# Low weight parts streamed in halves of 256 KB, their product moved to the last of three

### What is the reference?

```python
h = h + hybrid_mixer(rmsnorm(h, norm1_g), w_in, ..., w_out)   # z = xn @ w_in; mLSTM heads, GLA heads; y @ w_out
h = h + hierarchical_moe(rmsnorm(h, norm2_g), ...)            # top-1 group of 4, top-2 experts of its 8
return rmsnorm(h, final_norm_g)[:, N_META:]

# the part that this change acts on
z = (xn @ w_in).astype(F32)          # xn: 2064 x 1024, w_in: 1024 x 3608
qk_m, v_m, o_m, ig, fg, q_g, k_g, v_g, gate_g, code_g = jnp.split(z, IN_SPLITS...)
```

### Which lines change?

Each entry of 512 KB is loaded as two transfers of 256 KB, one per row block, with a pair of signals for each half (loaded, used) in place of one for the slot. TensorE waits for a half just ahead of the product that reads it. In each row block the product with the low weights now stands last, but for the last row block of a group, where the product that closes the accumulation stays last. Each half is given back after its own product. The store of the entries and the size of the ring are as they were.

```diff
-        ring_loaded = [sem(f"ring_loaded{i}") for i in range(RING_W)]
-        ring_used = [sem(f"ring_used{i}") for i in range(RING_W)]
+        ring_loaded = [[sem(f"ring_loaded{slot}_{i}") for i in range(2)] for slot in range(RING_W)]
+        ring_used = [[sem(f"ring_used{slot}_{i}") for i in range(2)] for slot in range(RING_W)]
...
             def load_split(m, e):
-                slot, i = e % RING_W, e // RING_W
-                sp.wait_ge(ring_used[slot], m * PER_SLOT + i)
-                sp.dma_start(ring[:, slot, :].bitcast(F32), t["w_split"][e]).then_inc(ring_loaded[slot], 16)
+                slot = e % RING_W
+                for i in range(2):
+                    half = slice(i * W, (i + 1) * W)
+                    sp.wait_ge(ring_used[slot][i], m * PER_SLOT + e // RING_W)
+                    sp.dma_start(ring[:, slot, half].bitcast(F32), t["w_split"][e][:, half]).then_inc(ring_loaded[slot][i], 16)
...
                     if isinstance(m, int) and m == 0:
                         pe.wait_ge(lo_done, e + 1)
-                    else:
-                        pe.wait_ge(ring_loaded[e % RING_W], m * (16 * PER_SLOT) + 16 * (e // RING_W + 1 - PER_SLOT))
...
                         nc.tensor.matmul(dst, xhi[:, k, :], hi_w(g, pos, i), start=first, stop=False)
-                        mm = nc.tensor.matmul(dst, xhi[:, k, :], lo_w(g, pos, i), start=False, stop=False)
-                        if i == 1:
-                            mm.then_inc(ring_used[e % RING_W], 1)
-                        mm = nc.tensor.matmul(dst, xlo[:, k, :], hi_w(g, pos, i), start=False, stop=last)
-                return mm
+                        if not last:
+                            nc.tensor.matmul(dst, xlo[:, k, :], hi_w(g, pos, i), start=False, stop=False)
+                        if not (isinstance(m, int) and m == 0):
+                            pe.wait_ge(ring_loaded[e % RING_W][i], m * (16 * PER_SLOT) + 16 * (e // RING_W + 1 - PER_SLOT))
+                        nc.tensor.matmul(dst, xhi[:, k, :], lo_w(g, pos, i), start=False,
+                                         stop=False).then_inc(ring_used[e % RING_W][i], 1)
+                        if last:
+                            mm = nc.tensor.matmul(dst, xlo[:, k, :], hi_w(g, pos, i), start=False, stop=True)
+                if 3 in places:
+                    return mm
...
-                        v.wait_ge(ring_used[e % RING_W], e // RING_W)
+                        for i in range(2):
+                            v.wait_ge(ring_used[e % RING_W][i], e // RING_W)
```

### Where does the old version spend its time?

One profiled execution on the slowest core, in us unless ns is written; L12 is line 12 of the kernel. 1 busy time (PEld: TensorE's weight loads), 2 busy tenths in 40 slices (PEclk: granted clock), 3 DMA queues, 4 the chain that ended last, 5 costly groups with the idle time before them and its releaser, 6 DMA issues. The chain is left out here.

```text
span 1998.6 us, 29281 instructions
## 1 busy us (share of the span) xinstructions
PE 1810.6 (91%) x9504; PEld 1448.7 (72%) x9505; DVE 974.2 (49%) x2731; ACT 631.1 (32%) x1129; POOL 277.2 (14%) x414
## 2 busy tenths in 40 slices
PE   5699999999999999999996799984999999999990
PEld 4477777877778877778876688864777777777760
DVE  4636665666665666655666456654121221221224
ACT  5634443434443344433345322211011111111113
POOL 4000000000000000000002300012122222222225
PEclk8899999999999999999997899985999999999995
DMA  8887777677877777767775244327699877887739
GB/s 311 342 273 266 276 263 244 238 267 256 292 244 249 243 271 275 267 237 249 257 252 210 97 149 167 148 95 318 232 355 313 298 237 243 254 273 214 226 84 346
DMA packets 131048, 491.22 MB, mean 246 GB/s; under 512 B 17898, under 2 KB 20276, under 8 KB 118724
## 3 DMA queue, kind: packets, MB, share of 16 engines
q1 hardware_dynamic: 111860, 421.95, 58.5%
q0 software_dynamic: 14400, 51.52, 10.4%
q10 hardware_dynamic: 4752, 17.30, 2.3%
HBM read 416.14 MB, written 74.58 MB: 246 GB/s over the span
## 5 line engine op out<-in xcount | busy, mean ns | idle before, releaser
L725 PE MATMUL bank<-w_in_hi,x_hi 128*128 128x512 f32 x952 | 403.5, 424 | 40.8 <-DVE w_ring L1013 19.0
L729 PE MATMUL bank<-w_in_hi,x_lo 128*128 128x512 f32 x952 | 379.7, 399 | 0.0
L726 PE MATMUL bank<-w_ring,x_hi 128*128 128x512 f32 x952 | 379.5, 399 | 0.0
L1832 PE MATMUL bank<-region 128*128 x1536 | 342.6, 382 | 2.6 <-DVE region L1951 2.1
L1832 PEld LDWEIGHTS bank<-region 128*128 128x128 f32 x1536 | 293.9, 191 | 63.2 <-issue 25.2
L725 PEld LDWEIGHTS bank<-w_in_hi,x_hi 128*128 128x128 f32 x952 | 181.2, 190 | 113.2 <-DMA w_ring<-w_split_dram 40.3
L729 PEld LDWEIGHTS bank<-w_in_hi,x_lo 128*128 128x128 f32 x952 | 181.0, 190 | 43.6
L726 PEld LDWEIGHTS bank<-w_ring,x_hi 128*128 128x128 f32 x952 | 181.8, 191 | 33.0
L1861 PE MATMUL bank<-region,hidT 128*128 x376 | 173.7, 605 | 0.0
L1959 DVE TENSOR_TENSOR hid<-silu_gate,bank 128x256 f32<-128x256 f32 x48 | 20.2, 421 | 312.5 <-ACT silu_gate L1772 312.5
L446 POOL TENSOR_TENSOR rs<-ms,mhalf 128x8 f32<-128x8 f32 x17 | 28.0, 1647 | 736.2 <-DVE ms L1230 736.2
(11 more groups left out here) (303 smaller groups left out, 2701.7 us busy)
## 6 DMA issues: line engine op xcount, KB each, us to landing
w_ring<-w_split_dram SPq DMA_DIRECT2D x448, 512.0 KB, 4.5
region<-w_gate SPq DMA_DIRECT2D x32, 1024.0 KB, 5.0
region<-w_up SPq DMA_DIRECT2D x32, 1024.0 KB, 7.2
region<-w_down SPq DMA_DIRECT2D x32, 1024.0 KB, 11.8
w_split_dram<-w_ring SPq DMA_DIRECT2D x28, 512.0 KB, 8.0
yT_dram<-conv_tanh ACTq DMA_DIRECT2D x17, 512.0 KB, 5.4
x_in<-x ACTq DMA_DIRECT2D x16, 512.0 KB, 6.4
yT<-yT_dram SPq DMA_DIRECT2D x16, 512.0 KB, 4.6
```

Of the source, the lines that this page charges most:

```text
L725: nc.tensor.matmul(dst, xhi[:, k, :], hi_w(g, pos, i), start=first, stop=False)
L726: mm = nc.tensor.matmul(dst, xhi[:, k, :], lo_w(g, pos, i), start=False, stop=False)
L729: mm = nc.tensor.matmul(dst, xlo[:, k, :], hi_w(g, pos, i), start=False, stop=last)
L1832: mm = nc.tensor.matmul(bank[2 + p][:, i * D_EXPERT:(i + 1) * D_EXPERT], xT[p][:, k, :], w, start=(k == 0), stop=(k == KT - 1))
```

### How long did it take before?

| | |
|---|---|
| median of three runs | 2000.72 us (2000.07 to 2005.41) |
| the profiled execution | 2000.41 us, span 1998.6 us |
| TensorE busy in the span | 1810.6 us (91%) |
| VectorE, ScalarE busy | 974.2 us (49%), 631.1 us (32%) |
| mean DMA rate | 246 GB/s |
| from 400 to 800 us: TensorE busy, DMA share, rate | 388.13 us of 400, 0.75, 262 GB/s |

### What was predicted before the run?

The prediction took TensorE in the mixer as the bound, losing about 31 us to waits for the ring's transfers. Half of that saved gave 2000.7 - 15.5, so 1985 us, in a range of 1970 to 2003.

### What happened to the run time?

| | before | after |
|---|---|---|
| median of six runs | 2002.7 us (2000.07 to 2005.41) | 1969.39 us (1967.4 to 1970.95) |
| span of the profiled execution | 1998.6 us | 1966.3 us |
| first to last start of the `c_split` products, chunk 0 to chunk 16 | 114.7 to 1079.4: 964.7 us | 113.3 to 1048.0: 934.7 us |

The `c_split` products are small ones of every chunk (L852 before, L857 after) that the change leaves alone, so the time between them is the length of the mixer's stage.

A forecast was written before the change was run, and what follows sets the result against it.

The forecast's parts named there:

- TensorE sets the pace, and the ring's waits are its loss: Mixer: TensorE busy 388.13 of 400 us; first weight loads wait 38.1 us for ring transfers, costing about 31 us.
- The time for a refill grows from 4.4 to 5.3 us, against 4.5 us to land: Mixer's ring: each half given back and wanted at the same product, 0.9 us more for refill; latency waits should go.
- In a run of projections slack only postpones the wait, for want of bandwidth, so I take half of the 31 us: Mixer's projection runs: demand some 375 GB/s against the queue's 346, so only 15.5 us counted as saved.
- the half: Share of the ring waits' 31 us cost in the mixer taken as saved: 15.5 us.
- If a byte in 2 KB packets costs a tenth more, the kernel is slower, 2007 us: Ring transfers: 315 GB/s instead of 346 adds 22 us where 15.5 are saved; slower had chance 0.15.

### Why was the prediction right in its mechanism and counted only half of the gain?

**The main cause.** The ring's round trip was too short for its transfers, and the change gives it more time by giving back and awaiting each half apart. Six kernels, each a small edit from the one above it, show it (medians):

| kernel | products between give-back and wait, of 24 | time |
|---|---|---|
| before | 19 | 2002.7 us |
| 256 KB transfers, but given back and awaited together | 19 | 2001.72 us |
| each half given back after its own low product | first half 22, second 19 | 1988.53 us |
| each half also awaited at its own row block | 22 | 1972.29 us |
| each half awaited just ahead of its low product | 23 | 1969.73 us |
| and the low product last: the changed kernel | 23 | 1969.39 us |

Giving back apart is worth 13.2 us and awaiting apart 16.2 us. The wait one product later is worth 2.6 us by the medians, but 1.3 us when each is taken against the kernel before in its own comparison (which took 2002.7, 2001.75 and 2002.97 us in the three): its sign is likely and its size open. The size of the transfers (ratio 1.0, interval [0.9988, 1.0012]) and, once each half has its own signals, the order of the products (0.3 us) are worth nothing that can be measured beside these.

**"TensorE sets the pace, and the ring's waits are its loss": right.** From 150 to 1250 us the weight load's waits for the ring fell from 38.1 us to 2.6 us, no other wait grew by as much as 1 us there, and the stretch from the first to the last `c_split` product, a small one that every chunk has, fell from 964.7 to 934.7 us. These 30.0 us are most of the 33.3 us; in the profiled executions, 32.3 us apart, 1.4 us more lie ahead of that stretch and 0.9 us behind it. The prediction had put the waits' cost at 31 us, by 0.70 us lost for 0.85 recorded in one of them.

**"The time for a refill grows from 4.4 to 5.3 us, against 4.5 us to land": right, and enough.** One product more (0.23 us) gave 12 us, in a kernel that kept entries of 512 KB and moved the low product last (1989.82 us, 20 products, 21 for every fourth entry); three more gave 22.7 us, with entries of 512 KB and both low products at an entry's end (1979.04 us, 22 products). The gain per product shrinks as the waits run out: from 22 to 23, with halves, it is 1 to 3 us. The Trainium skill, DMA: Bandwidth & Descriptors, section Rules for kernel authors, says to issue a transfer early and wait on its semaphore late. By that rule, the traces agree: the steps that helped are an earlier issue (13.2 us) and a later wait (16.2 us).

**"In a run of projections slack only postpones the wait, for want of bandwidth, so I take half of the 31 us": this step failed.** Nearly the whole 31 us came back. The prediction compared the demand inside such a run, 375 GB/s, with the queue's 346 GB/s, and cut the gain in half without a row for how long a run lasts. In the timeline from 150 to 1060 us each chunk has seven runs of 12 projection products, one of 24 and one of 60, which is ten entries with no other product among them. The waits lay in the long one. Its time from the first start to the last was 15.6 us at the median before and is 13.85 us now, the pace of 0.235 us a product with no wait left; over the 15 long runs that start there it is 25.5 us of the 30.0 us. One of them, first and last start, before:

```profile
579.58 0.47 PE L725 MATMUL bank<-w_in_hi,x_hi 128*128 128x512 f32 x1
...
594.75 0.39 PE L729 MATMUL bank<-w_in_hi,x_lo 128*128 128x512 f32 x1
```

and after, with the two queues that carried data from 563.1 to 577 us (packets, MB, share of the engines' time; q1 is the ring's):

```profile
563.09 0.48 PE L725 MATMUL bank<-w_in_hi,x_hi 128*128 128x512 f32 x1
...
576.94 0.40 PE L733 MATMUL bank<-w_in_hi,x_lo 128*128 128x512 f32 x1
```

```profile
q1 hardware_dynamic: 2483, 4.53, 90.9%
q10 hardware_dynamic: 136, 0.49, 8.9%
```

Bandwidth was used up in that run, as the prediction feared: the two shares add up to 99.8%. But ten entries are 5.24 MB and the queue brought 4.53 MB meanwhile, so only 0.71 MB, an entry and a third, had to be there already, in a ring of four slots. The shortfall ends before the slack does, and the wait that was to be postponed hardly comes: 12 of the 15 long runs took 13.84 to 13.86 us, the others 14.01, 14.10 and 14.83 us. Over a chunk of 934.7 / 16 = 58.4 us the queue has time to spare: from 200 to 1000 us its share rose only from 69.8% to 73.4%. The term to replace is the half: it measured about all of it.

**"If a byte in 2 KB packets costs a tenth more, the kernel is slower, 2007 us": did not occur.** The queue's engine time for a megabyte rose by 1.1%, from 2.90 to 2.93 us, and the kernel with the smaller transfers alone took 2001.72 us against 2002.97 us for the kernel before in the same comparison. The Trainium skill, DMA: Bandwidth & Descriptors, section Bandwidth, advises transfers of at least 1 MiB for 75% of the peak, from a table of transfers issued by GpSimd. No run here had ring transfers of 1 MiB, so the advice itself is not tested; from 512 to 256 KB, issued by SyncE with more than one in flight (4.3 us to land, one every 1.04 us on average), the loss was the 1.1% above.

**The order of the products, half of the change's description, gives nothing once the halves are there.** With halves in the old order the kernel took 1969.73 us. In a ring, moving the use of a slot later inside the entry moves its give-back later by the same amount. With its own signal for each half the count is 23 in either order. It matters only where one wait covers two uses: with whole entries the order alone takes the wait from ahead of the first product to ahead of the third, and the give-back from the fifth to the sixth, which is the one product gained there (two in a group's closing entry, which is still given back in the fifth).

**What stays open.** At equal counts (22) halves took 1972.29 us and whole entries 1979.04 us. That only 256 KB have to move after the last give-back is the likely reason, and it fits that giving the first half back early was worth 13.2 us; the two kernels also differ in the order of their products, and no run held that fixed with whole entries at 22.

### What carries over to other kernels?

For a ring that is refilled as it is read, count the steps between the give-back of a piece and the wait for its next content and multiply by the pace of a step. Where that is about the landing time of the refill, as here with 4.43 against 4.5 us, each step more is worth taking, by a signal for each part that is read apart and by a wait directly ahead of the reader. Splitting the transfers while both halves were still given back and awaited together did nothing here. A new order inside the entry paid only where one wait covered two uses.

Whether bandwidth will eat the gain takes two readings. One is the longest run without other work: what it reads less what the queue brings meanwhile, against what the ring holds (here 0.71 MB against four slots of 0.52 MB). The other is the queue's share over a whole period (here 0.70 to 0.73 of the engines' time), which says that the ring can fill up again before the next such run. The demand at the peak alone says neither.

### What did the runs show that was not expected?

Landing time hardly followed the size: half the size took the median only from 4.5 to 4.3 us. The shortest were 3.0 and 2.5 us, so much of the median is likely a wait for what is in flight ahead, which no run took apart. With both halves issued at once it was 3.9 us, in the kernel that gained nothing, so a shorter median from issue to landing proves no gain either.

An issue costs SyncE's queue 0.32 us at the median for either size. Before and in the changed kernel (minimum, median, maximum in ns):

```profile
L344 SPq DMA_DIRECT2D w_ring<-w_split_dram x448: 319/320/430, 94.6 to 1060.6; - x150
L346 SPq DMA_DIRECT2D w_ring<-w_split_dram x896: 319/320/1463, 94.1 to 1029.1; - x180
```

Where both halves were issued together, the median was 0.43 us. 448 more issues at 0.32 us are 143 us more work for that queue, which is off the path: it waited 804.9 us for TensorE's low product before and still 596.4 us after.

Waits recorded for one engine and releaser are not comparable across kernels that wait in other places or for two signals at once. From 150 to 1250 us the weight load's waits at the ring are 38.1 us in the kernel before (2002.7 us) and 4.2 us in the equally slow one with halves given back and awaited together (2001.72 us), where 35.5 us more stand under "issue" at the same line. Whole entries with the low product last (1989.82 us) show 34.9 us, and with both low products late (1979.04 us) 19.7 us. So look at all idle of the line that waits. The length of the stage, from one fixed line's first start to its last, ranks the four as the times do: 964.7, 961.5, 957.4 and 944.0 us.
